# Feed-forward down projection: seven block products for eight in three of four k chunks

## The chip, the cores and the metric

The kernel runs on one core of one Trainium2 chip. The metric is the device time of one launch in microseconds (us): before the change the median of three runs is 2092.68 us (2092.55 to 2092.88). The core has five engines that run side by side, each from a queue of its own in program order, and that meet only through semaphores: PE (TensorE: matrix products; its weight loads are shown apart as PEld), DVE (VectorE), ACT (ScalarE), POOL (GpSimd) and SP (here it only issues DMAs). Matrix products accumulate in PSUM; everything else is worked on in SBUF, 128 partitions wide.

## The reference, cut to what matters

A small network of 256 tokens and width 2048: two attention layers, a layer of mixers, and a gated feed-forward layer with a last norm. The change concerns the feed-forward layer alone:

```
D_FF = 3 * D_MODEL                              # 6144
def conv_ffn(h, w_up, conv_w, w_down):          # h: 256 x 2048, float32
    gate, val = jnp.split(h @ w_up, 2, axis=-1)
    gate = causal_dwconv(gate, conv_w)
    return (jax.nn.gelu(gate) * val) @ w_down   # (256 x 6144) @ (6144 x 2048)
x = rmsnorm(x + conv_ffn(rmsnorm(x, norm2_w), w_up, conv_w, w_down), final_norm_w)
```

Everything is float32. The kernel keeps that precision by splitting each operand of a product into a high part (rounded to the narrow format fp32r that TensorE reads at full rate) and a low part (what is left), and by adding three products: high x high, low x high, high x low.

## The kernel before, in words

The feed-forward layer runs over three groups `g` of 2048 of the 6144 hidden columns (`FFN_GROUPS`). A group has 12 weight panels of 512 columns and 2048 rows: four of the gate, four of the value, and four that multiply the group's gated values back down (the "down" panels, each 512 columns of the result). A panel is four chunks `c` of 512 rows; a chunk's weights are 1 MB.

A chunk passes through four engines. SP loads it into one of four buffers `raw[:, c]` (`load_down`, L338), once DVE has read what lay there (semaphore `lo_ready`). ACT rounds it into `w_hi[:, c % 2]` (`split`, L455, recorded at L453), once PE has used what lay there (`w_used`). DVE subtracts, `w_lo = raw - w_hi` (`split`, L947 to 949). PE then runs 24 products of a down chunk in `deproject` (L1816): for four blocks `k` of 128 rows and two halves `t` of 128 tokens, high tokens x high weights (L1833), low tokens x high weights (L1834), and later high tokens x low weights (L1838). `w_hi` and `w_lo` have two places each, so ACT and DVE run at most two chunks ahead of PE.

The four down panels of a group use the two halves of the PSUM tile `acc` in turn. When a panel is done, DVE adds its bank to the result in `resid` (`add_resid`, L1002). The tokens of the down panels (`ff_gate`, the gated values) are split by POOL, 512 hidden columns after each value panel: a rounding copy (L1700) and a subtraction (L1702), signalled by `ff_split`. That is all that POOL does in this layer. The order on each engine is the order of the code; no scheduler moves anything. The last group's last panel is run in another order (`last_panel`, L1842), so that the final norm can begin early.

Of the kernel before, what the change touches and what calls it, by code (L numbers as in the profile page):

```python
# [42 lines left out]
FFN_GROUPS = 3  # L43

# [69 lines left out]
def program(nc, a):  # L114

    ctx = ExitStack()
    with ctx:
# [23 lines left out]
        sb("apart", [P, APART])  # L141
        with nc.sbuf_tensor("proj", [P, 64, S], F32) as proj:
# [4 lines left out]
        ff_hi, ff_lo = ff_x[:, :, 0, :], ff_x[:, :, 1, :]  # L147
        acc = ctx.enter_context(nc.psum_tensor("acc", [P, 2, 2 * PANEL], F32))
# [37 lines left out]
        gates_mm, gates_x, gates_exp, gates_w, gates_ln, gates_g, gates_cum, gates_ready = (  # L186
            sem(n) for n in ("gates_mm", "gates_x", "gates_exp", "gates_w", "gates_ln", "gates_g", "gates_cum",
                             "gates_ready"))
# [13 lines left out]
        gw_high, gw_low, gates_out, gates_turned = (  # L202
            sem(n) for n in ("gw_high", "gw_low", "gates_out", "gates_turned"))
        ff_conv, ff_gelu, ff_scaled, ff_val, ff_split, final_landed = (
            sem(n) for n in ("ff_conv", "ff_gelu", "ff_scaled", "ff_val", "ff_split", "final_landed"))

# [93 lines left out]
        v_bank = lambda g: acc_bank((1, 0, 2)[g])  # L300

# [21 lines left out]
        def _(sp):  # L323
# [112 lines left out]
            with sp.Fori(0, FFN_GROUPS) as g:  # L436
# [4 lines left out]
                with sp.Fori(0, 4) as q:  # L441
                    load_down(gp + q + 8, down, q * PANEL, g * D)
# [8 lines left out]
        def _(act):  # L451
# [14 lines left out]
            def panel(gp, out, between=None, late=False, flip=0):  # L466


                for c in range(4):
                    if c % 2 == 1 and not (late and c == 1):  # L470
                        low_to(gp, c // 2, out(c // 2), flip)
                    if c < 2:
                        split(gp, c + 2)
                    else:
                        split(gp + 1, c - 2)
# [164 lines left out]
            def mixers(p, c):  # L640
# [3 lines left out]
                if (p, c) == (0, 0):  # L644
                    act.wait_ge(mid_landed, 16 * 8)
                    copy(gw_hi, gate_w).then_inc(gw_high, 1)
                if (p, c) == (0, 3):
                    act.wait_ge(gates_mm, 1)
                    copy(gates_t, aux[0:12, 0, 0:S]).then_inc(gates_out, 1)

                if (p, c) == (1, 2):
                    act.wait_ge(gates_x, 1)
                    f(g_u, g_u, ACT.Exp)
                    f(exp_a_log, a_log, ACT.Exp).then_inc(gates_exp, 1)
                if (p, c) == (1, 3):
                    act.wait_ge(gates_w, 1)
# [3 lines left out]
                    ins.then_inc(gates_ln, 1)  # L660
# [8 lines left out]
                if (p, c) == (4, 0):  # L669
                    act.wait_ge(lru_sig, LRU_B)  # L670
                    act.wait_ge(gates_ready, 1)
# [115 lines left out]
            def ffn():  # L787
# [11 lines left out]
                def val_panel(g, i):  # L799
# [6 lines left out]
                    panel(gp, out, gelu(g, i))  # L806

                def group(g, last=False):
                    with act.Fori(0, 4) as i:
                        gate_panel(g, i)  # L810
                    with act.Fori(0, 4) as i:
                        val_panel(g, i)
                    gp = g * N_FFN + (AT_FFN + 8)
                    if last:
                        last_panels(gp)
                    else:
                        paired(act, 4, lambda i, parity: out_panel(gp + i))

                def last_panels(gp):

                    for i in range(N_OUT - 1):
                        out_panel(gp + i, lambda c: summed_squares(4, gp, i - 1) if c == 1 and i > 0 else None,
                                  last=i == N_OUT - 2)
# [22 lines left out]
                group(0)  # L846
                with act.Fori(1, FFN_GROUPS - 1) as g:
                    group(g)
                group(FFN_GROUPS - 1, last=True)

# [90 lines left out]
        def _(dve):  # L941
# [9 lines left out]
            def panel(gp, out, between=None, before=None, late=False, unfinished=False):  # L951


                for c in range(3 if unfinished else 4):
# [8 lines left out]
                    if c < 2:  # L963
                        split(gp, c + 2)
                    else:
# [244 lines left out]
            def mixers(p, c):  # L1210
# [11 lines left out]
                if (p, c) == (0, 1):  # L1222
                    dve.wait_ge(gw_high, 1)
                    tt(gw_lo, gate_w, gw_hi.bitcast(F32), ALU.subtract).then_inc(gw_low, 1)
# [1123 lines left out]
```

## Time and profile before

| | |
|---|---|
| median of three runs | 2092.68 us |
| span of the profiled execution | 2091.2 us (the 1.5 us to the median lie around the span) |
| PE busy | 2078.1 us, 99% |
| DVE busy | 1315.9 us, 63% |
| ACT busy | 965.4 us, 46% |
| POOL busy | 130.0 us, 6% |
| down panels of group 0 | 1466.46 to 1553.53 us |
| down panels of group 1 | about 1732 to 1819 us |
| down panels of group 2 | about 1998 to 2084 us, the last one in `last_panel` |

A duration on PE overlaps the next one's, since products are pipelined: the pace is read from the starts. A duration on DVE or POOL runs from its start to its end, and holds any time that the instruction was kept waiting after it had started; the idle time ahead of an instruction stands apart in brackets, with the one that ended it.

### The profile page before, as it was taken

Reading aid. Unit: us, or ns where it says so; the run is one execution under the profiler, and the core shown is the slowest. Engines: PE = TensorE matmul, PEld = TensorE weight load, DVE = VectorE, ACT = ScalarE, POOL = GpSimd, SP = SyncE. Lnnn points to the kernel's source line nnn. Section 1 sums busy time; section 2 is a strip of 40 time slices with the busy share of each in tenths; the row PEclk is TensorE's granted clock in tenths of the full one; section 3 lists DMA queues with packets and bytes.
Section 4 is the critical chain, followed back from the end, with each engine's and each line's share of the span. In section 5 each row is a group of like instructions: output and inputs, shape, how many; then the busy total and the mean of one; then the engine's idle time right before and its main releaser. Section 6 shows DMA issues by size and latency. Waiting matters only on the chain.

```text
span 2091.2 us, 28218 instructions
## 1 busy us (share of the span) xinstructions
PE 2078.1 (99%) x11365; PEld 1802.8 (86%) x11365; DVE 1315.9 (63%) x1395; ACT 965.4 (46%) x1022; POOL 130.0 (6%) x78
## 2 busy tenths in 40 slices
PE   9999999999999999999999999999999999999998
PEld 8888888888888888888888888888888888888887
DVE  6666656565556557567788655776546764467655
ACT  6444445444444446544667344355333443343433
POOL 0000000000011000020000200012100121000210
PEclk9999999999999999999999999999999999999999
DMA  9755555656656657645554045555565555556553
GB/s 343 242 181 181 181 164 189 195 182 189 191 174 188 187 168 247 197 154 171 171 184 150 26 166 197 196 181 192 191 201 182 192 191 191 191 189 194 182 200 121
DMA packets 318030, 387.38 MB, mean 185 GB/s; under 512 B 9354, under 2 KB 251483, under 8 KB 317659
## 3 DMA queue, kind: packets, MB, share of 16 engines
q1 hardware_dynamic: 309499, 373.93, 55.2%
q10 hardware_dynamic: 8416, 11.78, 1.6%
q8 instruction: 90, 1.47, 0.3%
q14 instruction: 25, 0.20, 0.0%
HBM read 383.58 MB, written 4.69 MB: 186 GB/s over the span
## 4 chain that ended last, share of the span: by engine, by line
PE 97%; DVE 2%; ACT 1%; issue 0%; DVEq 0%; ACTq 0%
PE acc L1778 39%; PE acc L1788 20%; PE acc L1838 8%; PE acc L1833 8%; PE acc L1834 8%; PE acc L1751 2%; PE acc L1750 2%; PE acc L1755 2%; PE aux L1940 1%; PE aux L1966 1%; PE aux L1951 1%; PE aux L2169 1%; PE aux L1866 1%; PE acc L1719 0%; PE acc L1723 0%
## 5 line engine op out<-in xcount | busy, mean ns | idle before, releaser
L949 DVE TENSOR_TENSOR w_lo<-raw,w_hi 128x2048 fp32r<-128x2048 f32 x343 | 795.2, 2319 | 541.7 <-ACT w_hi L453 541.6
L453 ACT ACTIVATE w_hi<-raw 128x2048 fp32r<-128x2048 f32 (+2 forms) x351 | 663.0, 1889 | 675.3 <-PE acc L1788 314.2
L1778 PE MATMUL acc<-act_x,w_hi 128*128 128x512 f32 x2112 | 510.9, 394 | 0.2 <-ACT w_hi L453 0.2
L1778 PEld LDWEIGHTS acc<-act_x,w_hi 128*128 128x128 f32 x2112 | 390.1, 188 | 77.4 <-issue 0.4
L1778 PE MATMUL acc<-ff_x,w_hi 128*128 128x512 f32 x1536 | 366.6, 391 | 0.0
L1778 PEld LDWEIGHTS acc<-ff_x,w_hi 128*128 128x128 f32 x1536 | 282.4, 188 | 54.7
L1788 PEld LDWEIGHTS acc<-act_x,w_lo 128*128 128x128 f32 x2112 | 270.6, 191 | 10.1
L1788 PE MATMUL acc<-act_x,w_lo 128*128 128x256 f32 x2112 | 274.7, 283 | 0.0
L1788 PEld LDWEIGHTS acc<-ff_x,w_lo 128*128 128x128 f32 x1536 | 196.9, 191 | 7.5
L1788 PE MATMUL acc<-ff_x,w_lo 128*128 128x256 f32 x1536 | 199.4, 283 | 0.0
L1833 PE MATMUL acc<-w_hi,act_x 128*128 128x512 f32 x464 | 181.0, 390 | 0.8 <-DVE act_x L1434 0.8
L1834 PE MATMUL acc<-w_hi,act_x 128*128 128x512 f32 x464 | 180.6, 389 | 0.0
L1838 PE MATMUL acc<-w_lo,act_x 128*128 128x512 f32 x464 | 114.6, 389 | 0.0
L1833 PEld LDWEIGHTS acc<-w_hi,act_x 128*128 128x128 f32 x464 | 87.1, 188 | 19.2 <-DVE act_x L1434 1.2
L1838 PEld LDWEIGHTS acc<-w_lo,act_x 128*128 128x128 f32 x464 | 87.1, 188 | 18.1
L1834 PEld LDWEIGHTS acc<-w_hi,act_x 128*128 128x128 f32 x464 | 87.1, 188 | 17.9
L1833 PE MATMUL acc<-w_hi,ff_x 128*128 128x512 f32 x256 | 100.2, 391 | 0.0
L1834 PE MATMUL acc<-w_hi,ff_x 128*128 128x512 f32 x256 | 99.7, 389 | 0.0
L453 ACT ACTIVATE proj<-acc 128x512 f32<-128x512 f32 x67 | 39.9, 596 | 121.4 <-PE acc L1788 115.8
L1700 POOL CAST act_x<-ff_gate x12 | 38.2, 3184 | 758.3 <-DVE ff_gate L1476 758.3
L996 DVE TENSOR_TENSOR proj<-acc,proj 128x512 f32<-128x512 f32 x66 | 45.5, 690 | 51.5 <-ACT proj L453 51.4
L581 ACT ACTIVATE work<-work,small 128x256 f32<-128x256 f32 (+1 forms) x64 | 29.5, 462 | 104.7 <-DVE small L1110 55.1
(327 smaller groups left out, 1796.2 us busy)
## 6 DMA issues: line engine op xcount, KB each, us to landing
raw<-in_ffn_up SPq DMA_DIRECT2D x96, 1024.0 KB, 5.1
raw<-in_w_in_c SPq DMA_DIRECT2D x64, 1024.0 KB, 5.6
raw<-in_w_in_ab SPq DMA_DIRECT2D x49, 1024.0 KB, 5.1
raw<-in_ffn_down SPq DMA_DIRECT2D x48, 1024.0 KB, 5.0
raw<-in_w_in SPq DMA_DIRECT2D x40, 1024.0 KB, 5.2
raw<-in_w_out_ab SPq DMA_DIRECT2D x16, 1024.0 KB, 5.2
raw<-in_w_out_c SPq DMA_DIRECT2D x16, 1024.0 KB, 5.2
raw<-in_w_out SPq DMA_DIRECT2D x16, 1024.0 KB, 5.0
```

The costliest lines, as they stand in the source:

```text
L453: copy = lambda out, in_, **k: nc.scalar.activation(out, in_, ACT.Copy, **k)
L949: tt(w_lo[:, c % 2], raw[:, c], w_hi[:, c % 2].bitcast(F32), ALU.subtract).then_inc(lo_ready, 1)
L996: tt(out, halves(h ^ flip)[:, :, 0, :], out, ALU.add).then_inc(summed, 1)
L1700: copy(hi, y).then_inc(ff_val, 1)
L1750: mm(out(t), x(act_hi, k, t), w_hi[:, c % 2, k, :], start=(c == 0 and k == 0), stop=False)
L1751: mm(out(t), x(act_lo, k, t), w_hi[:, c % 2, k, :], start=False, stop=False)
L1755: ins = mm(out(t), x(act_hi, k, t), w_lo[:, c % 2, k, :], start=False, stop=(c == 3 and k == QK - 1))
L1778: mm(out(j), wide(w_hi[:, c % 2])[:, k, j * P:(j + 1) * P], x[:, 8 * r + k, :, :].rearrange("p a s -> p (a s)"), start=(r == 0 and k == 0) ...
L1788: ins = mm(out(j)[:, 0:S], wide(w_lo[:, c % 2])[:, k, j * P:(j + 1) * P], x[:, 8 * r + k, 0, :], start=False, stop=(r == 1 and k == 7), sk ...
L1833: mm(out(t), x(hi, k, t), w_hi[:, c % 2, k, :], start=(c == 0 and k == 0), stop=False)
L1834: mm(out(t), x(lo, k, t), w_hi[:, c % 2, k, :], start=False, stop=False)
L1838: ins = mm(out(t), x(hi, k, t), w_lo[:, c % 2, k, :], start=False, stop=(c == 3 and k == QK - 1))
```

## The change

Two neighbouring down panels `2q` and `2q+1` are now worked as a pair, in four units `v` of 512 rows of both panels (2 MB of weights). Five pairs are run so: two in groups 0 and 1, and the first in group 2; the last two panels stay as they were. A unit is a product of two 2x2 block matrices: two halves of 128 tokens, two halves of 256 rows, two panels of 512 columns. In units 0, 1 and 2 it is computed by Strassen's identity (in Winograd's form) with seven block products instead of eight; unit 3 is plain.

For that, POOL forms four sums of token blocks for each of the three row chunks (`sum_tokens`, once per group, then split into high and low parts) and four sums of weight blocks for each fast unit (`sum_weights`, 128 x 1024 elements each). ACT and DVE split seven pieces of 128 x 1024 for a fast unit: three straight from `raw`, four of the sums. The seven products go to seven PSUM banks (four in `aux`, three in `acc`), which stay open over the three units; DVE and ACT combine them at the pair's end. The loops over groups are written out, and eight semaphores of another layer are merged into three (the freed ones are used here).

The diff, cut to its core (SP, ACT, DVE, POOL, PE in turn):

```diff
+UNITS = ((True, 0), (True, 1), (True, 2), (False, 3))
+        def operands(v):
+            one, two = raw[:, 2 * (v % 2)], raw[:, 2 * (v % 2) + 1]
+            return (one[:, 0:2], one[:, 2:4], weight_sum(0), weight_sum(1), weight_sum(2), two[:, 2:4], weight_sum(3))
+        piece_of = lambda w, j: w[:, j // 2 % 2, 2 * (j % 2):2 * (j % 2) + 2]
...
+            def load_pair(g, q):
+                gp = down_panel(g, q)
+                for at in range(8):
+                    h, c = at % 2, at % 4
+                    row = g * D + UNITS[at // 2][1] * PANEL
+                    sp.wait_ge(lo_ready, 4 * gp + at - 3)
+                    sp.dma_start(raw[:, c], down[row:row + PANEL, (2 * q + h) * PANEL:(2 * q + h + 1) * PANEL
+                                                 ].rearrange("(k p) n -> p k n", p=P)).then_inc(raw_landed[c], 16)
...
+                def high_of_piece(g, q, v, j):
...
+                    if j >= 4:
+                        act.wait_ge(sum_used, 6 * u + j - 3)
...
+                    if j in OF_SUM:
+                        act.wait_ge(weights_summed, 4 * u + OF_SUM[j])
+                    ins = copy(piece_of(w_hi, j), operands(v)[j])
...
+                def low_of_piece(g, q, v, j):
+                    if j < LAST_PIECE:
+                        dve.wait_ge(sum_hi, 6 * fast_unit(g, q, v) + j + 1)
+                    else:
+                        dve.wait_ge(hi_ready, unit_begin(g, q, v) + 2)
+                    ins = tt(piece_of(w_lo, j), operands(v)[j], piece_of(w_hi, j).bitcast(F32), ALU.subtract)
+                    if j < LAST_PIECE:
+                        ins.then_inc(sum_lo, 1)
+                    else:
+                        ins.then_inc(lo_ready, 2)
...
+                def down_pair(g, q, then):                       # DVE; `left`, `right`, `pair` are columns
...
+                    tt(resid[:, 0, left], resid[:, 0, left], aux[:, 0, :], ALU.add).then_inc(combined, 1)
+                    tt(both, both, aux[:, 2, :], ALU.add).then_inc(combined, 1)
+                    tt(resid[:, :, right], resid[:, :, right], aux[:, 1, :].unsqueeze(1).broadcast_to([P, NT, PANEL]), ALU.add
+                       ).then_inc(combined, 1)
+                    dve.wait_ge(combined, 6 * n + 2)
+                    tt(both_more, both, aux[:, 3, :], ALU.add).then_inc(combined, 1)
+                    dve.wait_ge(upper_done, n + 1)
+                    dve.wait_ge(combined, 6 * n + 3)
+                    tt(resid[:, 0, pair], resid[:, 0, pair], acc[:, 0, :], ALU.add).then_inc(evacuated, 2)
+                    then()
+                    dve.wait_ge(w_used, 4 * gp + 8)
+                    tt(resid[:, 1, pair], resid[:, 1, pair], acc[:, 1, :], ALU.add).then_inc(evacuated, 2)
...
+            def sum_tokens(g, s):
...
+                tt(one, a21, a22, add).then_inc(tokens_summed, 1)
+                tt(three, a11, a21, sub).then_inc(tokens_summed, 1)
...
+            def sum_weights(g, q, v):
+                gp, u = down_panel(g, q), fast_unit(g, q, v)
+                one, two = 2 * (v % 2), 2 * (v % 2) + 1
+                b11, b21, b12, b22 = raw[:, one, 0:2], raw[:, one, 2:4], raw[:, two, 0:2], raw[:, two, 2:4]
+                pool.wait_ge(raw_landed[one], 16 * (gp + v // 2) + 16)
+                pool.wait_ge(raw_landed[two], 16 * (gp + v // 2) + 16)
+                if u > 0:
+                    pool.wait_ge(sum_lo, 6 * u - 3)
+                tt(weight_sum(0), b12, b11, sub).then_inc(weights_summed, 1)
+                if u > 0:
+                    pool.wait_ge(sum_lo, 6 * u - 2)
+                pool.wait_ge(weights_summed, 4 * u + 1)
+                tt(weight_sum(1), b22, weight_sum(0), sub).then_inc(weights_summed, 1)
+                if u > 0:
+                    pool.wait_ge(sum_lo, 6 * u - 1)
+                tt(weight_sum(2), b22, b12, sub).then_inc(weights_summed, 1)
...
+                tt(weight_sum(3), b21, weight_sum(1), sub).then_inc(weights_summed, 1)
+            for g in range(FFN_GROUPS):
+                for i in range(4):
+                    if i == 3:
+                        sum_weights(g, 0, 0)
+                    split_tokens(g, i)
+                    if i in FAST_K:
+                        sum_tokens(g, FAST_K.index(i))
+                for v in FAST_AT[1:]:
+                    sum_weights(g, 0, v)
+                if g < FFN_GROUPS - 1:
+                    for v in FAST_AT:
+                        sum_weights(g, 1, v)
...
+            def fast_products(g, q, v, x):
...
+                for j, (out, operand) in enumerate(pieces):
...
+                    pe.wait_ge(*((sum_hi, 6 * u + j + 1) if j < LAST_PIECE else (hi_ready, n + 2)))
+                    high, low = piece_of(w_hi, j), piece_of(w_lo, j)
+                    for k in range(2):
+                        mm(out, operand(0, k), high[:, k, :], start=(s == 0 and k == 0), stop=False)
+                        mm(out, operand(1, k), high[:, k, :], start=False, stop=False)
+                    pe.wait_ge(*((sum_lo, 6 * u + j + 1) if j < LAST_PIECE else (lo_ready, n + 2)))
+                    for k in range(2):
+                        ins = mm(out, operand(0, k), low[:, k, :], start=False, stop=(closed and k == 1))
+                    if j < LAST_PIECE:
+                        ins.then_inc(sum_used, 1)
+                    else:
+                        ins.then_inc(w_used, 2)
...
-                deproject(gp + 8, 4 if g < FFN_GROUPS - 1 else 3, act_hi, act_lo,
-                          lambda c: pe.wait_ge(ff_split, 4 * g + c + 1))
+                down_pair(g, 0)
+                if g < FFN_GROUPS - 1:
+                    down_pair(g, 1)
+                else:
+                    deproject(gp + 10, 1, act_hi, act_lo, after_pair=True)
```

On DVE, at the down panels of one group, the program had before a body of one low part per chunk and one addition per panel (L949 is the subtraction, L1002 the addition to `resid`):

```order
L949 TENSOR_TENSOR w_lo<-raw,w_hi 128x2048 x3
L1002 TENSOR_TENSOR resid<-resid,acc 128x2x512
L949 TENSOR_TENSOR w_lo<-raw,w_hi 128x2048 x4
L1002 TENSOR_TENSOR resid<-resid,acc 128x2x512
L949 TENSOR_TENSOR w_lo<-raw,w_hi 128x2048
```

Now the second and third fast unit of a pair, the plain unit and the first additions stand there as follows (L1613 is `low_of_piece`, `work` holds the weight sums, L1622 is the plain unit):

```order
L1613 TENSOR_TENSOR w_lo<-raw,w_hi 128x1024 x2
L1613 TENSOR_TENSOR w_lo<-work,w_hi 128x1024 x3
L1613 TENSOR_TENSOR w_lo<-raw,w_hi 128x1024
L1613 TENSOR_TENSOR w_lo<-work,w_hi 128x1024
L1613 TENSOR_TENSOR w_lo<-raw,w_hi 128x1024 x2
L1613 TENSOR_TENSOR w_lo<-work,w_hi 128x1024 x3
L1613 TENSOR_TENSOR w_lo<-raw,w_hi 128x1024
L1613 TENSOR_TENSOR w_lo<-work,w_hi 128x1024
L1622 TENSOR_TENSOR w_lo<-raw,w_hi 128x2048 x2
L1639 TENSOR_TENSOR resid<-resid,aux 128x512
L1640 TENSOR_TENSOR work<-work,aux 128x512
```

A unit that had two subtractions of 2048 elements has seven of 1024 where it is fast; all of them read two tiles of SBUF, and their order alternates between pieces of `raw` and pieces that POOL has written.

On POOL the whole layer was a loop of two instructions for each value panel:

```order
L1700 COPY act_x<-ff_gate 128x4x256
L1701 ISA
L1702 ISA
L1702 TENSOR_TENSOR act_x<-ff_gate,act_x 128x4x256
```

Now, at the end of the value panels and through the pair, the sums of the first units stand around the split of the last value panel (L1876 and L1878 are the split, L1913 to L1928 the four weight sums):

```order
L1928 TENSOR_TENSOR work<-raw,work 128x1024
L1876 CAST act_x<-ff_gate 128x4x256
L1878 TENSOR_TENSOR act_x<-ff_gate,act_x 128x4x256
L1913 TENSOR_TENSOR work<-raw 128x1024
L1917 TENSOR_TENSOR work<-raw,work 128x1024
L1920 TENSOR_TENSOR work<-raw 128x1024
L1928 TENSOR_TENSOR work<-raw,work 128x1024
L1913 TENSOR_TENSOR work<-raw 128x1024
```

POOL, which did nothing during a down stage but one split, now has twelve sums of 1024 elements in each pair, in the same stretch as DVE's 21 short subtractions.

## Rows read from the trace of the kernel before

**Rows 1.** The page: busy time, and the chain that ended last.

```profile
PE 2078.1 (99%) x11365; PEld 1802.8 (86%) x11365; DVE 1315.9 (63%) x1395; ACT 965.4 (46%) x1022; POOL 130.0 (6%) x78
...
PE 97%; DVE 2%; ACT 1%; issue 0%; DVEq 0%; ACTq 0%
```

**Rows 2.** Timeline of PE, down stage of group 0: start, duration, what, count.

```profile
1466.46 0.40 PE L1833 MATMUL acc<-w_hi,act_x 128*128 128x512 f32 x1
...
1470.12 1.98 PE L1838 MATMUL acc<-w_lo,act_x 128*128 128x512 f32 x8
1471.93 0.39 PE L1833 MATMUL acc<-w_hi,act_x 128*128 128x512 f32 x1
...
1553.53 2.65 PE L1778 MATMUL acc<-ff_x,w_hi 128*128 128x512 f32 x11
```

**Rows 3.** Windows: a stretch of value panels' group, then two down stages; busy us by engine.

```profile
core 0: us, PE busy (x) PEld busy (x) DVE busy (x) ACT busy (x) POOL busy (x), PEclk, DMA share, GB/s
1300.00:1466.50 166.50, 166.50 (x960) 147.18 (x959) 112.88 (x113) 79.11 (x57) 16.74 (x6) 1.00 0.58 189
1466.50:1553.50 87.00, 87.00 (x386) 72.04 (x385) 42.32 (x21) 31.15 (x17) 5.60 (x2) 1.00 0.58 194
```

**Rows 4.** Groups by form on DVE: busy us, mean ns, idle before.

```profile
L949 DVE TENSOR_TENSOR w_lo<-raw,w_hi 128x2048 fp32r<-128x2048 f32 x343 | 795.2, 2319 | 541.7 <-ACT w_hi L453 541.6
L1465 DVE TENSOR_TENSOR ff_gate<-ff_gate,token_scale 128x1024 f32 x12 | 14.6, 1214 | 0.0
L1002 DVE TENSOR_TENSOR resid<-resid,acc 128x1024 f32<-128x1024 f32 x23 | 28.0, 1216 | 16.1 <-PE acc L1838 16.1
```

**Rows 5.** Groups by form on ACT.

```profile
L453 ACT ACTIVATE w_hi<-raw 128x2048 fp32r<-128x2048 f32 x343 | 656.3, 1913 | 675.2 <-PE acc L1788 314.2 <-PE acc L1838 281.3 <-PE acc L1755 62.5
L453 ACT ACTIVATE w_hi<-raw 128x1024 fp32r<-128x1024 f32 x4 | 4.2, 1054 | 0.1
```

**Rows 6.** Groups by form on POOL.

```profile
L1700 POOL CAST act_x<-ff_gate x12 | 38.2, 3184 | 758.3 <-DVE ff_gate L1476 758.3
L1702 POOL TENSOR_TENSOR act_x<-ff_gate,act_x x12 | 28.9, 2406 | 2.2 <-POOL act_x L1700 2.2
...
L1672 POOL TENSOR_TENSOR proj<-proj,work 128x512 f32<-128x512 f32 x3 | 4.2, 1399 | 210.1 <-DVE proj L1340 210.1
L1663 POOL TENSOR_TENSOR work<-work 128x256 f32<-128x256 f32 x4 | 2.8, 732 | 0.1
...
L1660 POOL TENSOR_TENSOR work<-proj 128x1020 f32<-128x1020 f32 x1 | 1.9, 1886 | 0.0
L1660 POOL TENSOR_TENSOR work<-work 128x762 f32<-128x762 f32 x1 | 1.5, 1451 | 0.0
```

**Rows 7.** Timeline of POOL around 918 us.

```profile
918.35 1.89 POOL L1660 TENSOR_TENSOR work<-proj 128x1020 f32<-128x1020 f32 x1
920.30 2.13 POOL L1659 COPY work<-work 128x6 f32<-128x6 f32 x1
```

**Rows 8.** Timeline of DVE in the same stretch.

```profile
918.45 3.93 DVE L949 TENSOR_TENSOR w_lo<-raw,w_hi 128x2048 fp32r<-128x2048 f32 x1 [0.32 <-ACT w_hi L453]
```

**Rows 9.** Timeline of all engines in the last value panel of group 0.

```profile
1450.20 2.40 POOL L1702 TENSOR_TENSOR act_x<-ff_gate,act_x  x1 [0.18 <-POOL act_x L1700]
...
1451.91 2.84 DVE L949 TENSOR_TENSOR w_lo<-raw,w_hi 128x2048 fp32r<-128x2048 f32 x1 [2.79 <-ACT w_hi L453]
...
1458.98 2.08 PE L1788 MATMUL acc<-ff_x,w_lo 128*128 128x256 f32 x16
```

**Rows 10.** DMA issues: tensor, queue, count, KB each, median us to landing.

```profile
raw<-in_ffn_down SPq DMA_DIRECT2D x48, 1024.0 KB, 5.0
...
raw<-in_w_in_ab SPq DMA_DIRECT2D x4, 512.0 KB, 8.9
```

**Rows 11.** Windows, a stage of short products; the third column from the right is the granted clock.

```profile
1140.00:1150.00 10.00, 8.75 (x67) 7.96 (x66) 9.45 (x27) 6.53 (x11) 4.47 (x4) 1.00 0.26 99
```

**Rows 12.** Windows, the end of the kernel, after the last product.

```profile
2084.00:2086.00 2.00, 0.04 (x1) 0.00 (x0) 1.44 (x3) 1.02 (x3) 0.00 (x0) 1.00 0.00 0
2086.00:2088.00 2.00, 0.00 (x0) 0.00 (x0) 1.11 (x3) 0.94 (x1) 0.00 (x0) 0.90 0.23 86
2088.00:2091.00 3.00, 0.00 (x0) 0.00 (x0) 0.00 (x0) 0.00 (x0) 0.00 (x0) 0.50 0.76 292
```

More of the change, by code:

```diff
@@ L464, in low_to, with panel @@
                 copy(out, halves(h ^ flip)[:, :, 1, :]).then_inc(low_copied, 1)
-            def panel(gp, out, between=None, late=False, flip=0):
+            def panel(gp, out, between=None, late=False, flip=0, tail=None):
                 for c in range(4):
@@ new lines, in down_pair @@
+                def down_pair(g, q, then):
+                    n = 2 * g + q
+                    for v, (fast, _) in enumerate(UNITS):
+                        if fast:
+                            for j in range(4 if v == 0 else 0, LAST_PIECE + 1):
+                                high_of_piece(g, q, v, j)
+                        else:
+                            for h in range(2):
+                                high_of_plain(g, q, v, h)
+                    act.wait_ge(sum_used, 6 * (fast_unit(g, q, LAST_FAST)) + 1)
+                    if n > 0:
+                        act.wait_ge(combined, 6 * n)
+                    copy(both, aux[:, 0, :]).then_inc(first_copied, 1)
+                    then()
@@ L844, in last_panels @@
                         act.dma_start(a["out"][t * P:(t + 1) * P, LEFT], resid[:, t, LEFT]).then_inc(stored, 16)
[L846 to L849, printed above, removed]
+                for g in range(FFN_GROUPS):
+                    group(g, last=g == FFN_GROUPS - 1)
             act.dma_start(flat_proj[:, 48 * S - NK:49 * S], a["x_begun"]).then_inc(x_begun_landed, 16)
@@ L949, in split, with panel @@
                 tt(w_lo[:, c % 2], raw[:, c], w_hi[:, c % 2].bitcast(F32), ALU.subtract).then_inc(lo_ready, 1)
-            def panel(gp, out, between=None, before=None, late=False, unfinished=False):
+            def panel(gp, out, between=None, before=None, late=False, unfinished=False, tail=None):
                 for c in range(3 if unfinished else 4):
@@ L1497, in down, with begin_pair, begin_panel @@
+                def begin_pair(g, q):
+                    for j in range(4):
+                        low_of_piece(g, q, 0, j)
+                def begin_panel(gp):
+                    for c in range(2):
+                        split(gp, c)
                 def down(g, last=False):
@@ L1814, in out_part, with deproject @@
                     ins.then_inc(w_used, 1)
[L1816 removed]
+            def deproject(gp0, n, hi, lo, ready=None, between=None, order=range(4), begun=0, after_pair=False):
                 for i in range(n):
@@ new lines, in plain_products @@
+            def plain_products(g, q, v, x):
+                n, last = unit_begin(g, q, v), v == len(UNITS) - 1
+                first = not any(not fast for fast, _ in UNITS[:v])
+                for h in range(2):
+                    out = lambda t: acc[:, t, h * PANEL:(h + 1) * PANEL]
+                    pe.wait_ge(hi_ready, n + 1 + h)
+                    for rows in ((0,), (1,)) if last and h == 1 else ((0, 1),):
+                        for k in range(QK):
+                            for t in rows:
+                                mm(out(t), x(act_hi, k, t), w_hi[:, h, k, :],
+                                   start=(first and h == 1 and t == 1 and k == 0), stop=False)
+                                mm(out(t), x(act_lo, k, t), w_hi[:, h, k, :], start=False, stop=False)
+                        if rows[0] == 0:
+                            pe.wait_ge(lo_ready, n + 1 + h)
+                        for k in range(QK):
+                            for t in rows:
+                                ins = mm(out(t), x(act_hi, k, t), w_lo[:, h, k, :], start=False,
+                                         stop=(last and k == QK - 1))
+                        if rows == (0,):
+                            ins.then_inc(upper_done, 1)
+                    ins.then_inc(w_used, 1)
```

272 lines of the change are left out of this document (207 added, 65 removed).

## The prediction, made before the change was run

> **What bounds the kernel now.** I read the page first. PE is busy 99% of the span and makes 97% of the chain that ended last [rows 1]: the time is the sum of PE's products, and the other engines only have to keep up. The timeline of PE gives the pace in the stage that is changed. The first down product of group 0 starts at 1466.46, the second chunk at 1471.93, and the next group's first product at 1553.53 [rows 2]. That is 16 chunks of 24 products in 87.07 us: 5.44 us a chunk, 0.2267 us a product, without a gap. The 0.39 us that a product shows is its length in the pipeline and not its pace.
>
> The windows then say how much room the others have there: of 87.0 us DVE works 42.3, ACT 31.2 and POOL 5.6 [rows 3]. It looks like plenty. The question is whether this room can be used by DVE and POOL at the same time, and for that the timelines around a meeting of the two are read below.
>
> **What PE saves.** A fast unit has 7 blocks of 6 products, 42, where the same work had 48. At 0.2267 us that is 9.52 us for 10.88. There are 15 such units (three in each of five pairs): 90 products, 20.4 us. Were nothing else to change, the span would be 2070.8 us.
>
> **What DVE is given, by itself.** Seven subtractions of 1024 elements a unit. A tensor-tensor instruction of that size takes 1.21 us [rows 4], so 8.5 us a unit, below PE's 9.52: alone, it would just fit. The additions at a pair's end (three of 1024 and one of 512 that read PSUM first, later ones from SBUF) stand behind the plain unit's subtractions, beside PE's 10.9 us of plain products; I cost them at nothing. Without that cover they would be some 1.2 us for each of six or so, 7 us a pair.
>
> **What ACT is given.** Seven roundings of 1.05 us [rows 5], 7.4 us a unit: hidden. One wait is new. The plain unit's first rounding (1.91 us) must wait until PE has used the sixth piece of the unit ahead, and PE then has only the seventh piece left, 6 x 0.2267 = 1.36 us: about 0.6 us a pair.
>
> **What POOL is given, and what that does to DVE.** Four sums of 1024 elements a unit. The nearest row is the flat sum of 1020 elements, 1.89 us; below it lies 762 elements at 1.45, above it the split's subtraction of 1024 in four strips, 2.41 [rows 6]. I take 1.89, since the weight sums are flat too, and keep 1.45 and 2.41 as ends.
>
> The price is not POOL's own time. At 918.35 POOL starts that sum; at 918.45 DVE starts a subtraction from two tiles of SBUF that otherwise takes 2.32 [rows 4], and it takes 3.93 [rows 8]: 1.6 us more, nearly all that was left of the sum. POOL's next instruction, a copy of six elements, then takes 2.13 [rows 7], until DVE is done. At 1451.91 the same: 2.84, where the other sum ran until 1452.60 [rows 9]. So a DVE instruction with both inputs in SBUF and a POOL instruction wait for one another whole; they don't share. All 21 short subtractions of a pair are of that kind.
>
> How long POOL needs is also where a page of the Trainium skill speaks. "GPSIMD Engine Reference", section "Performance versus the Vector engine", gives 4497 ns for a sum of 2048 float32 elements, some 2.6 cycles for each; by that a sum of 1024 would be an estimate of 2.25 us. The row of 1020 elements at 1.89 is shorter. The sum below goes by the row; by the page it would be 60 x 0.36 = 22 us longer.
>
> **The sum.** A fast unit on DVE, when all four sums meet a subtraction: 8.5 + 4 x 1.6 = 14.9 us, and PE waits for it, since its 9.52 us are less. PE can't run ahead either: a piece's low products need its low part, and there are places for four pieces. A pair: 3 x 14.9 + 10.88 + 0.6 = 56.2 us, for two panels at 43.5: 12.7 us longer. Five pairs: +63 us, PE's saving included.
>
> Two corrections. In the first pair of each group POOL's split of the last value panel falls into the pair (a copy, of whose 3.18 us most was spent waiting in the one case, and 2.41): some 3 us of DVE waiting, three times, +9. In the second pair of groups 0 and 1 the first unit's loads are only issued when the third fast unit ahead has been read (`lo_ready`), so that its sums start late, in the plain unit. A load takes 5.0 us to land, and up to 8.9 where several are queued [rows 10]: within the plain unit's 10.9. Its first two sums meet no subtraction (-2 x 1.6, twice), but later pieces wait for the third and fourth sum in turn; I take -1.5 for each, -3. In all +69: a span of 2160.2, and with the 1.5 us that lie around it a median of about 2162.
>
> **Other edits, at nothing.** The token sums add to POOL, in each of three value panels, four sums of 256 (0.73 each), two copies and two sums of 512 (at most 1.40 each) to the split's 5.6 [rows 6]: 14 us of a value panel's 22.3, and DVE meets those as well. But there the low part that ended at 1454.75 was only used at 1458.98 [rows 9], 4.2 us later, and one instruction of POOL takes at most 2.4 of this. Were that cover gone, nine panels would lose up to 2.4 us each, 22 in all. The written-out loops and the merged semaphores keep order and waits; the page shows no issue time on the chain (0%) [rows 1] that they could shorten. The end of the kernel is as it was.
>
> **The rivals.**
> *The sums hide.* POOL runs a unit ahead and meets DVE only when DVE would be idle. For it: in the down stage DVE has been idle for half of the time [rows 3], and a sum needs only data that lie there. Against it: both engines now have more work than PE's time; 21 subtractions and 12 sums of a pair are 25.4 + 22.7 = 48 us, and PE needs 39.5. If half the sums met nothing: 69 - 30 x 1.6 = +21, 2114. If DVE and POOL did not hinder each other at all, PE would be the bound again, with 0.6 us a pair at the plain unit and some 1 us at each pair's start: -20.4 + 8 = -12, about 2080, faster; between 2072 and 2085. It decides from the point where a fast unit has fewer than 1.4 meetings of its four: 8.5 + 1.4 x 1.6 = 10.7, and 3 x 10.7 + 10.88 + 0.6 is the 43.5 of before. The meetings at 918 and 1451 us [rows 7 to 9] speak against it.
> *The sums are longer than the flat row*, 2.41 us as the split's: 60 x 0.52 = +31, 2193.
> *PE's clock falls.* With PE waiting over a third of a fast unit (9.52 of 14.9 us worked), between pieces, it could go from its upper to its lower level (2.4 to 1.2 GHz). A product would then take 0.453 us, a fast unit 19.0 and a plain one 21.8, a pair 78.9: +35.4 x 5 = 177, about 2270. In a stage where PE was busy 8.75 of 10 us, with 67 short products, it stays at 1.00 [rows 11]; at the kernel's end, with no product left, it falls to 0.50 [rows 12]. "TensorE: Matmul & The Clock Gate" of the Trainium skill, Part 1, says that the clock follows how busy PE has been of late. The stretch of 8.75 in 10 us is less busy than full and kept it; none of before is as idle as a fast unit would be.
>
> **How the numbers follow.** Nearly all sums meet (2140 to 2180): 0.62. About half of them meet (2100 to 2140): 0.14. Longer sums (2180 to 2200): 0.11. The clock falls: 0.03. No hindrance, faster: 0.08; something between, within 0.2% (4 us, about what a measurement of this kernel tells from no change): 0.02. The likeliest gives 2162. The range 2105 to 2200 leaves out the faster case, the clock, and the lower edge of the half-met case. So faster 0.08, same 0.02, slower 0.90.
>
> **What would show it.** In the profile after: PE's share falls to about 95%, with some 90 us of idle ended by DVE's low parts (L1613); the groups put L1613 well above its 1.21 us, about 2.1 on the mean, bimodal near 1.2 and 2.8; POOL's sums (L1913 to L1928) stand at more than 1.89, up to 2.8; a fast unit lasts 12 to 19 us, the down stage of group 0 about 114 us for 87; the value panels keep their 22.3 us, and the clock stays at 1.00 there. Were L1613 near 1.2 us throughout, the mechanism is wrong; were PE's products further apart than 0.23 us without a wait, it is the clock.

## The result, and the profile after

The changed kernel takes 2191.66 us (median of four runs, 2190.39 to 2192.02), the kernel before 2092.72 beside it: 1.0471 times as long, 95% interval 1.0456 to 1.0486, or 99 us more. I had forecast 2162 with a range of 2105 to 2200: the sign and the mechanism came, but the loss is 99 us where 69 were worked out.

The page of the changed kernel, busy times and the chain, against [rows 1]:

```profile
PE 2081.4 (95%) x11275; PEld 1784.4 (81%) x11275; DVE 1530.5 (70%) x1500; ACT 1016.5 (46%) x1100; POOL 427.3 (20%) x210
...
PE 83%; DVE 10%; POOL 4%; issue 2%; ACT 2%; DVEq 0%; ACTq 0%; POOLq 0%
```

PE has 90 products fewer and yet as many busy microseconds: ahead of a wait the last product shows its whole 0.39 us (its pace is 0.23), and the two behind the wait show 0.73 for 0.62. DVE and POOL are on the chain now. The list of PE's waits (us in total, times, longest) names what it waits for:

```profile
PE aux L2119 <- DVE w_lo L1613: 55.9, 30, 5.3
PE acc L2119 <- DVE w_lo L1613: 35.2, 26, 1.7
PE acc L2136 <- ACT w_hi L493: 3.8, 5, 0.8
```

That is 91.1 us for low parts of fast units; before, such waits were 0.8 us in all. The windows of group 0's down stage, in the columns of [rows 3]: the first pair's three fast units, its plain unit, the second pair's fast units, five of their microseconds, and then the next group's eight gate and value panels:

```profile
1466.40:1520.40 54.00, 32.93 (x127) 22.36 (x127) 49.55 (x22) 22.31 (x22) 42.89 (x14) 1.00 0.24 86
1520.40:1531.40 11.00, 10.97 (x49) 9.12 (x50) 9.81 (x8) 4.19 (x4) 5.79 (x3) 1.00 0.92 345
1531.40:1580.40 49.00, 32.86 (x128) 23.82 (x126) 46.55 (x25) 21.80 (x21) 31.40 (x10) 0.97 0.27 92
1545.00:1550.00 5.00, 3.40 (x9) 2.73 (x10) 5.00 (x4) 1.06 (x1) 3.30 (x1) 0.66 0.00 0
1591.40:1769.50 178.10, 178.10 (x1025) 157.40 (x1024) 128.30 (x119) 72.59 (x52) 53.97 (x31) 1.00 0.58 190
```

In the fast units DVE is busy 49.6 of 54.0 us, and PE 32.9: the bound has changed engine. The plain unit runs at PE's pace. The whole stage goes from 1466.4 to 1591.4, 125 us for 87. The gate and value panels keep 22.3 us each at a clock of 1.00, though POOL now works 54 us beside eight of them.

The groups by form (busy us, mean ns, idle before), of the two forms of the low part on DVE and of the four weight sums on POOL, against [rows 4, 6]:

```profile
L1613 DVE TENSOR_TENSOR w_lo<-work,w_hi 128x1024 fp32r<-128x1024 f32 x60 | 137.6, 2321 | 2.8 <-ACT w_hi L493 2.3
L1613 DVE TENSOR_TENSOR w_lo<-raw,w_hi 128x1024 fp32r<-128x1024 f32 x45 | 106.9, 2402 | 5.1 <-ACT w_hi L493 5.1
```

```profile
L1920 POOL TENSOR_TENSOR work<-raw 128x1024 f32<-128x1024 f32 x15 | 50.4, 3358 | 4.6 <-DVE w_lo L1613 4.6
L1928 POOL TENSOR_TENSOR work<-raw,work 128x1024 f32<-128x1024 f32 x15 | 50.2, 3349 | 5.8 <-DVE w_lo L1613 5.8
L1913 POOL TENSOR_TENSOR work<-raw 128x1024 f32<-128x1024 f32 x15 | 48.1, 3206 | 42.5 <-DMA raw<-in_ffn_down 30.8 <-DVE w_lo L1613 11.8
L1917 POOL TENSOR_TENSOR work<-raw,work 128x1024 f32<-128x1024 f32 x15 | 43.5, 2897 | 2.1
```

Such means say that both are slowed; how, only the timelines show, of DVE and then of POOL in the first pair (start, duration):

```profile
1500.76 3.41 DVE L1613 TENSOR_TENSOR w_lo<-raw,w_hi 128x1024 fp32r<-128x1024 f32 x1
1504.09 3.41 DVE L1613 TENSOR_TENSOR w_lo<-work,w_hi 128x1024 fp32r<-128x1024 f32 x1
1507.42 1.21 DVE L1613 TENSOR_TENSOR w_lo<-raw,w_hi 128x1024 fp32r<-128x1024 f32 x1
```

```profile
1499.90 3.19 POOL L1917 TENSOR_TENSOR work<-raw,work 128x1024 f32<-128x1024 f32 x1
1503.04 3.38 POOL L1920 TENSOR_TENSOR work<-raw 128x1024 f32<-128x1024 f32 x1
1507.58 3.32 POOL L1928 TENSOR_TENSOR work<-raw,work 128x1024 f32<-128x1024 f32 x1 [1.16 <-DVE w_lo L1613]
```

The two engines take turns. The low part that starts at 1504.09 ends at 1507.50, 1.1 us after the sum's end at 1506.42: it stood for the sum's time and then ran its own 1.2. Where a low part starts ahead of the next sum, it takes 1.21 (1507.42), and the sum behind it waits in turn (1507.58). A sum whose start is free takes 2.40 (the shortest of L1917 is 2395 ns, of L1913 2409), and 3.36 where a low part comes between.

### The profile page after: what moved, and what is told of

Same layout as the page of the kernel before. It is cut to its first block, busy times and chain, and to the rows that moved or that the text cites. A ratio compares the mean times of both kernels' runs of the same rounds, so it can differ in the third digit from the quotient of the medians.

```text
span 2190.1 us, 28168 instructions
## 1 busy us (share of the span) xinstructions
PE 2081.4 (95%) x11275; PEld 1784.4 (81%) x11275; DVE 1530.5 (70%) x1500; ACT 1016.5 (46%) x1100; POOL 427.3 (20%) x210
## 4 chain that ended last, share of the span: by engine, by line
PE 83%; DVE 10%; POOL 4%; issue 2%; ACT 2%; DVEq 0%; ACTq 0%; POOLq 0%
PE acc L2017 36%; PE acc L2027 19%; DVE w_lo L1613 8%; PE acc L2077 4%; PE acc L2072 4%; PE acc L2073 4%; PE acc L1990 2%; PE acc L1989 2%; PE acc L1994 2%; PE aux L2247 1%; PE aux L2273 1%; PE acc L2136 1%; ACT w_hi L493 1%; PE acc L2138 1%; PE acc L2143 1%
## 5 line engine op out<-in xcount | busy, mean ns | idle before, releaser
L1057 DVE TENSOR_TENSOR w_lo<-raw,w_hi 128x2048 fp32r<-128x2048 f32 x303 | 711.5, 2348 | 421.8 <-ACT w_hi L493 421.7
L493 ACT ACTIVATE w_hi<-raw 128x2048 fp32r<-128x2048 f32 (+2 forms) x366 | 652.2, 1785 | 637.1 <-PE acc L2027 314.7
L2017 PEld LDWEIGHTS acc<-ff_x,w_hi 128*128 128x128 f32 x1536 | 282.4, 188 | 54.7
L2027 PEld LDWEIGHTS acc<-act_x,w_lo 128*128 128x128 f32 x2112 | 270.6, 191 | 10.1
L1818 POOL TENSOR_TENSOR work<-work 128x320 f32<-128x320 f32 x16 | 27.6, 1724 | 707.1 <-DMA work<-scratch_rpb_rows 707.1
L1613 DVE TENSOR_TENSOR w_lo<-work,w_hi 128x1024 fp32r<-128x1024 f32 x60 | 137.6, 2321 | 2.8 <-ACT w_hi L493 2.3
L1876 POOL CAST act_x<-ff_gate 128x1024 fp32r<-128x1024 f32 x12 | 15.5, 1288 | 518.4 <-DVE ff_gate L1586 518.4
L1613 DVE TENSOR_TENSOR w_lo<-raw,w_hi 128x1024 fp32r<-128x1024 f32 x45 | 106.9, 2402 | 5.1 <-ACT w_hi L493 5.1
L493 ACT ACTIVATE w_hi<-work 128x1024 fp32r<-128x1024 f32 x60 | 62.2, 1056 | 84.7 <-POOL work L1920 20.0
L2119 PE MATMUL aux<-w_lo,ff_s 128*128 128x512 f32 x90 | 31.5, 432 | 46.8 <-DVE w_lo L1613 46.8
L2077 PE MATMUL acc<-w_lo,ff_x 128*128 128x512 f32 x256 | 63.4, 390 | 0.8 <-DVE w_lo L1057 0.8
```

Source lines behind the costliest of these rows:

```text
L493: copy = lambda out, in_, **k: nc.scalar.activation(out, in_, ACT.Copy, **k)
L1057: tt(w_lo[:, c % 2], raw[:, c], w_hi[:, c % 2].bitcast(F32), ALU.subtract).then_inc(lo_ready, 1)
L1613: ins = tt(piece_of(w_lo, j), operands(v)[j], piece_of(w_hi, j).bitcast(F32), ALU.subtract)
L2017: mm(out(j), wide(w_hi[:, c % 2])[:, k, j * P:(j + 1) * P], x[:, 8 * r + k, :, :].rearrange("p a s -> p (a s)"), start=(r == 0 and k == 0) ...
L2027: ins = mm(out(j)[:, 0:S], wide(w_lo[:, c % 2])[:, k, j * P:(j + 1) * P], x[:, 8 * r + k, 0, :], start=False, stop=(r == 1 and k == 7), sk ...
L2077: ins = mm(out(t), x(hi, k, t), w_lo[:, c % 2, k, :], start=False, stop=(c == 3 and k == QK - 1))
```

## The experiments

All times stand beside runs of the kernel before on the same chip, at 2092.7 to 2092.9 us. e1 to e3 ask whether the sums are the cause, e4 to e6 why the loss is 30 us larger than forecast, and e7 to e11 what is left to gain.

**e1 and e2: the sums shorter.** Every weight sum is formed over 16, then over 512, of its 1024 elements; the rest of the places keeps old values, so the weights of these products are not the true ones.

```diff
+def part(v): return v[:, 0, 0:16]          # e2: v[:, 0, :]
-tt(weight_sum(0), b12, b11, sub)
+tt(part(weight_sum(0)), part(b12), part(b11), sub)     # and so the other three
```

> The kernel after, with each of the 60 weight sums on POOL over 16 of its 1024 elements (the rest of the sums is left out); instructions, waits and their order are the same. Theory (a POOL sum and a DVE subtraction wait for one another whole, so the price is the sum's length): the subtractions fall to about 1.2 us, a fast unit to PE's 9.5 us, and the time to 2080 to 2086, below the kernel before. Rival 1 (the price is the chain load, sum, rounding, subtraction, with its semaphore hops, whatever a sum's length): the time stays above 2150. Rival 2 (seven products in other banks run slower on PE): a fast unit stays above 11 us with no wait shown on PE.

> The same with each weight sum over 512 of its 1024 elements. Theory: a sum of some 1.0 us (504 elements took 1.03) adds 0.9 instead of 2.2 to the subtraction that it meets: 60 x 1.3 = 78 less than the kernel after, 2114 (2095 to 2130), on a line between the tiny and the whole sums. Rival 1: as the kernel after, 2190. A threshold (DVE has room up to about one meeting a unit, and only then PE waits) would show as less than half of the distance between tiny and whole sums.

Measured: e1 2088.76 us (ratio 0.998, 0.9971 to 0.999), e2 2126.75 (1.0162, 1.0142 to 1.0182). The time of e2 lies in the expected range, that of e1 above its 2080 to 2086. In e1 PE waits for low parts only 8.4 us in all, and a fast unit lasts 9.52 us, 1478.39 to 1487.91. So the whole loss hangs on the length of the sums; and even without them the seven products give 4 us, not 20: beside those 8.4 us, the most of which come where the first low parts meet the split of the last value panel, the plain unit's first rounding costs 0.7 to 0.8 us five times. At each of these 13 waits PE loses some 0.3 us more than the list shows, since products no longer overlap there: from a pair's first product to the plain unit's it takes 32.23 us (30.96 in a second pair) for the 28.56 of three fast units. Over the five pairs that is 15.8 of the 16.3 us that are missing. The row of e1's waits:

```profile
PE aux L2122 <- DVE w_lo L1613: 8.4, 8, 1.7
```

**e3: the sums on DVE.** `sum_weights` moves line by line from POOL to DVE, ahead of the low parts that use it (in a pair's first unit, behind the two low parts that need no sum).

```diff
 # down_pair on DVE, ahead of low_of_piece(g, q, v, j) of a fast unit
+sum_weights(g, q, v)
 # POOL, behind the token splits
-sum_weights(g, q, v)
```

> The kernel after, with the four weight sums of a unit moved from POOL to DVE, right ahead of the unit's subtractions; POOL keeps the tokens. DVE then has 11 instructions of 1.17 us a unit, 12.9, and meets nothing: less than the 17 us that seven subtractions and four meetings take now, though DVE does more work. Theory: a pair 3 x 12.9 + 10.9 + 0.6 = 50.2 for 43.5, so 2093 + 34 + some 9 at the starts of the pairs = 2136 (2120 to 2145). Rival (DVE was late because of its own work, not because of POOL): more work on DVE makes it slower than 2192.

Measured: 2155.2 us (1.03, 1.0283 to 1.0318). By form, a sum and a low part on DVE:

```profile
L1641 DVE TENSOR_TENSOR w_lo<-work,w_hi 128x1024 fp32r<-128x1024 f32 x60 | 79.8, 1368 | 5.3 <-ACT w_hi L493 5.3
L1623 DVE TENSOR_TENSOR work<-raw 128x1024 f32<-128x1024 f32 x15 | 18.3, 1218 | 0.0
```

A sum takes 1.22 us there, and the low parts fall to 1.37 and 1.33 on the mean: 12.7 us a unit (1537.00 to 1549.68), near the 12.9 expected. DVE with all of the work is faster than two engines that take turns. The whole is 10 us above the expected range. I put that excess down to PE: the four sums in a lump make its gaps longer (up to 3.8 us), and the clock falls, as windows of e3 show (third column from the right). No run takes the two apart.

```profile
1466.00:1490.00 24.00, 16.43 (x58) 12.39 (x58) 23.83 (x21) 11.09 (x11) 5.20 (x2) 0.87 0.24 87
1490.00:1510.00 20.00, 17.65 (x70) 14.03 (x69) 16.41 (x15) 9.69 (x10) 0.00 (x0) 0.90 0.33 111
```

**e4: six forms of a sum, in the kernel before.** POOL gets 24 subtractions in each down stage whose results nobody reads, four of each form (`idle` is a tile of its own, of 4096 elements; POOL's loop over the value panels is written out for it):

```diff
+tt(idle[:, 0:1024], idle[:, 1024:2048], idle[:, 2048:3072], sub)    # L1708: inputs 1024 apart
+tt(idle[:, 0:1020], idle[:, 1024:2044], idle[:, 2048:3068], sub)    # L1709: 1020 elements
+tt(idle[:, 0:1024], idle[:, 1025:2049], idle[:, 1024:2048], sub)    # L1710: one element apart
+...                                  # L1711: 4 x 255, as L1710; L1713: 1032 apart; L1714: one input twice
```

> The kernel before, with 24 POOL subtractions in each group's down stage on a tile of their own that nobody reads, in six forms: 1024 flat, 1020 flat, 1024 with both inputs in one tile one element apart, four rows of 255 in one tile, 1024 with the inputs 8 elements off the power of two, 1024 with one tile as both inputs. No semaphore ties them to DVE. Theory: DVE's subtractions of 2048 in the down stage rise from 2.29 to as much as 4.6 us and POOL's are lengthened too; DVE has some 4 us of room a chunk, so the time stays within 0.2% of before (2089 to 2097). Rival (what delayed DVE were data, not the engine POOL): the subtractions stay at 2.29. On the size: if the count decides, 1020 flat takes 1.9 us and 1024 flat 2.4; if the operands do, 1020 flat takes 2.4 and a form with both inputs in one tile 1.9.

Measured: 2101.18 us (1.0041, 1.0027 to 1.0056), outside of what was expected. Group 0's down stage keeps its length (1466.14 to 1553.21) although DVE's low parts go from 2.3 to 3.09 us there, since DVE has room. The 8 us are at the end, where the last panel leaves none: PE waits 5.6 us there. Four of the forms in e4's trace (ns: shortest, median, longest):

```profile
L1708 POOL TENSOR_TENSOR idle<-idle x12: 2390/4320/4437, 1474.0 to 2071.3; 128x1024 f32<-128x1024 f32 x12
L1709 POOL TENSOR_TENSOR idle<-idle x12: 2387/4324/4336, 1478.5 to 2074.6; 128x1020 f32<-128x1020 f32 x12
L1710 POOL TENSOR_TENSOR idle<-idle x12: 1889/3819/3822, 1481.0 to 2079.0; 128x1024 f32<-128x1024 f32 x12
L1714 POOL TENSOR_TENSOR idle<-idle x12: 1895/2756/3827, 1491.3 to 2085.7; 128x1024 f32<-128x1024 f32 x12
```

The shortest of each is the sum that met nothing. 1020 elements or 1024 make no difference; where the inputs lie does: 1.89 us for two inputs at one place or one element apart, 2.39 for inputs some 1024 apart (L1713, 1032 apart, 2400). The flat row of 1020 in [rows 6] that I had taken as the nearest is of the first kind: it adds to a row the same row, shifted by one element. The weight sums are of the second.

**e5: the last additions later.** In the trace after, PE's longest wait stands at the start of the second pair; three additions of the first pair are in front of a low part on DVE there:

```profile
1539.24 1.21 DVE L1650 TENSOR_TENSOR resid<-resid,acc 128x1024 f32<-128x1024 f32 x1
1540.38 1.76 DVE L1652 TENSOR_TENSOR resid<-resid,work 128x512 f32<-128x512 f32 x1
1542.06 3.35 DVE L1656 TENSOR_TENSOR resid<-resid,work 128x1024 f32<-128x1024 f32 x1
1545.34 1.21 DVE L1613 TENSOR_TENSOR w_lo<-work,w_hi 128x1024 fp32r<-128x1024 f32 x1
```

```profile
1546.61 1.22 PE L2119 MATMUL aux<-w_lo,ff_s 128*128 128x512 f32 x2 [5.33 <-DVE w_lo L1613]
```

```diff
 # down_pair on DVE, pair 0 of groups 0 and 1: the last two additions to resid
-tt(resid[:, 0, right], resid[:, 0, right], both, ALU.add)
-tt(row, row, both_more..., ALU.add)
 # down_pair, pair 1: behind low_of_piece(g, 1, 0, j) for j = 4, 5, 6
+last_additions(g, 0)
```

> The first pair's last two additions (1.76 and 3.35 us on DVE in the trace after) stand behind the low parts of the second pair's first unit instead of between its fourth and fifth, in groups 0 and 1. Theory (they are not hidden: PE waits 5.3 us behind them at that place): PE's wait there goes from 5.3 us to under 1.5, group 0's down stage from 125.1 to about 120, the whole 8 to 10 us less than after, about 2183 (2178 to 2187). Rival (the low parts are late there anyhow, since the sums meet them): the wait moves to the next low parts and the time stays at 2190 to 2193.

Measured: 2191.95 us (1.0472, 1.0458 to 1.0486): nothing. My theory fell. The same stretch of DVE in e5:

```profile
1539.30 1.21 DVE L1662 TENSOR_TENSOR resid<-resid,acc 128x1024 f32<-128x1024 f32 x1
1540.43 2.28 DVE L1613 TENSOR_TENSOR w_lo<-work,w_hi 128x1024 fp32r<-128x1024 f32 x1
1542.64 3.40 DVE L1613 TENSOR_TENSOR w_lo<-raw,w_hi 128x1024 fp32r<-128x1024 f32 x1
1545.97 3.40 DVE L1613 TENSOR_TENSOR w_lo<-work,w_hi 128x1024 fp32r<-128x1024 f32 x1
1549.29 0.68 DVE L1628 TENSOR_TENSOR resid<-resid,work 128x512 f32<-128x512 f32 x1
1549.89 3.40 DVE L1632 TENSOR_TENSOR resid<-resid,work 128x1024 f32<-128x1024 f32 x1
```

The sums that had met the additions now meet the low parts, and a low part pays the same 2.2 us for one. PE's wait of 5.33 became waits of 1.48, 1.66, 1.68 and 3.39. Where two engines take turns throughout, a wait's place says which instruction stood there, not what would be gained without it.

**e6: sums from near inputs.** Each sum takes one block twice, so that its inputs lie at one place; the true sums are left out.

```diff
-tt(weight_sum(0), b12, b11, sub)
+tt(weight_sum(0), b12, b12, sub)      # and so the other three
```

> Each weight sum takes one block twice (x - x), so both of its inputs lie in one place; the true sums are left out, their count, size, order and waits stay. Theory (the size of a sum was the mis-sized term): an unhindered sum takes 1.89 us instead of 2.40, the mean of the low parts L1613 falls from 2.32/2.40 to about 2.0, and 60 x 0.5 = 30 us go: about 2162 (2155 to 2170). Rival (each meeting costs DVE's own 1.2 us and more, whatever the sum's length): 2185 to 2192. Second rival (two equal addresses change how the sum hinders DVE altogether): below 2140.

Measured: 2162.33 us (1.0332, 1.0316 to 1.0347). One of the four sums (ns: shortest, median, longest):

```profile
L1920 POOL TENSOR_TENSOR work<-raw x15: 1893/2870/2876, 1469.7 to 2083.1; 128x1024 f32<-128x1024 f32 x15
```

A sum that meets nothing takes 1.89 us, one that meets a low part 2.87. Group 0's first pair lasts 59.4 us (1466.26 to 1525.69), the second 54.2 (to 1579.84). With e1 and e2 there are four lengths of a free sum: 0.22, 1.30, 1.89 and 2.40 us give 2088.8, 2126.8, 2162.3 and 2191.7 us. From the third to the fourth, 60 sums that are 0.51 longer cost 29.3 us, 0.96 us for each us of sum; from the first to the second it is 0.59, I take it because a part hides while DVE needs less than PE's 9.52.

**e7 and e10: one or two fast units.** Only chunk 0, or chunks 0 and 2, of a pair by seven products; sums on POOL.

```diff
-UNITS = ((True, 0), (True, 1), (True, 2), (False, 3))
+UNITS = ((True, 0), (False, 1), (False, 2), (False, 3))     # e10: ((True, 0), (False, 1), (True, 2), (False, 3))
```

> Only chunk 0 of a pair by seven products, chunks 1 to 3 plain; sums on POOL. Theory (a fast unit behind plain ones finds its four sums partly done, since PE is not behind DVE when it starts; it costs less than the third of a pair's 19 us): 5 units save 6.8 us of PE and lose some 4 us each, 2100 to 2115, about 2107. Rival (every fast unit costs the same, 99 / 15 = 6.6 us): 2092.7 + 33 = 2126.

> Chunks 0 and 2 of a pair by seven products, 1 and 3 plain; sums on POOL. Theory (DVE and POOL work one behind the other, and the stage lasts as long as the sum of the two where that is above PE's own time): a pair of after is 21 x 1.21 + 2 x 2.3 + 12 x 2.4 + 4 us of additions that can't run beside a sum = 62.8, measured 62.5 on the mean of group 0's; with two fast units 14 x 1.21 + 4 x 2.3 + 8 x 2.4 + 4 = 49.3, 5.8 us a pair over the 43.5 of before: about 2122 (2115 to 2135). Rival (each fast unit costs a third of what three cost): 2092.7 + 66 = 2159.

Measured: e7 2109.08 us (1.0078, 1.0063 to 1.0094), as expected; e10 2148.1 (1.0264, 1.0248 to 1.028), nearer to its rival. In e10 the first fast unit of group 0 lasts 18.5 us (1466.19 to 1484.69), the second 14.8 (1495.59 to 1510.36), and the plain unit between them keeps its 10.9. The room that DVE has in a plain unit is not passed on; I take it that the places for weights are why, since they let it run two chunks ahead and no more, but no run changes their number. So the sum of both engines' work over a pair is no bound that is reached; each fast unit is to be reckoned by itself.

**e8: one fast unit, sums on DVE.** The edit of e7 in the kernel of e3.

```diff
-UNITS = ((True, 0), (True, 1), (True, 2), (False, 3))
+UNITS = ((True, 0), (False, 1), (False, 2), (False, 3))
```

> Only chunk 0 by seven products, and its sums on DVE. Theory (12.7 us of DVE for a fast unit against 9.5 of PE, so 3.2 us short, of which the plain units around it give some back, since DVE needs 4.6 of their 10.9): 2090 to 2105, about 2099. Rival (a lump of DVE work holds PE as it did with three units, 62 / 15 = 4.2 us each): 2114.

Measured: 2117.7 us (1.0122, 1.0107 to 1.0138), near the rival and slower than e7. On POOL the sums of a lone fast unit run ahead, beside a plain one; on DVE they stand in the queue in front of the low parts that PE needs (PE waits 16.9 us for these, 13.1 in e7). The difference lies in the second pairs, whose fast unit lasts 16.3 us here and 12.5 in e7; in the first pairs, where no plain unit stands ahead, both last 14.9.

**e9 and e11: the fast unit third.** Chunks 0 and 1 are plain, chunk 2 fast; the waits and first products follow; ACT's first rounding behind a fast unit is done in two halves. e11 also works the three pieces that need no sum first.

```diff
+UNITS = ((False, 0), (False, 1), (True, 2), (False, 3))
 # high_of_plain on ACT, behind a fast unit
+act.wait_ge(sum_used, 6 * u - 1)
+copy(w_hi[:, h, 0:2], raw[:, 2 * (v % 2) + h, 0:2])
 act.wait_ge(sum_used, 6 * u)
+copy(w_hi[:, h, 2:4], raw[:, 2 * (v % 2) + h, 2:4]).then_inc(hi_ready, 1)
 # e11: operands of the seven pieces
+return (one[:, 0:2], one[:, 2:4], two[:, 2:4], weight_sum(0), weight_sum(1), weight_sum(2), weight_sum(3))
```

> One fast unit of a pair, the third (chunk 2) instead of the first, and the plain unit's first rounding behind it in two halves. Theory (DVE and POOL together have 8.5 + 3 x 4.6 + 4 x 2.4 = 31.9 us of work and some 7 of additions in a pair in which PE has 42.2, so the loss with the fast unit first is one of place: its low parts meet the last panel's split or the last pair's additions; third, its sums are formed beside the plain units ahead): PE waits for low parts under 1 us a pair, the 5 x 1.36 = 6.8 us that PE saves stay, 2086 to 2089, about 2087; faster than before by 0.2 to 0.3%. Rival (a fast unit costs DVE and POOL the same wherever it stands): as with the fast unit first, 2105 to 2112.

> As with the fast unit third, and its three pieces that need no weight sum are worked first, the sums' pieces behind them. Theory (what is left there is PE's wait of 0.5 to 0.7 us per fast unit, 2.8 in all, for the low parts of pieces that wait for a sum; 6 products later, 1.36 us, the sum is there): no wait of PE for L1615 over 0.2 us, 2 to 3 us less than with the fast unit third, 2088 to 2090, about 2088.8; faster than before by 4 us. Rival (the sums are delayed by the same time, since they meet the low parts that now come ahead of them): 2091, no change.

Measured: e9 2091.31 us (2091.19 to 2091.58), e11 2091.23 (2091.01 to 2091.62), the kernel before 2092.8 (2092.46 to 2092.99 over both); both ratios 0.9993, 0.9984 to 1.0002. Of the versions that leave nothing out these alone end below both kernels, 1.5 us below the one before; their runs and those of before don't overlap, but the interval holds 1. The 2086 to 2089 expected of e9 were missed. Against e7 18 us came back, and the rounding's wait is gone; that wait was 3.8 us of e7, so the place, which changed together with it, is most of the 18, though no run has the one without the other. What is left in e9, and then in e11, is a wait of PE in every fast unit, so that one lasts 10.1 to 10.6 us for 9.52:

```profile
PE aux L2117 <- DVE w_lo L1615: 2.8, 5, 0.7
```

```profile
PE acc L2117 <- DVE w_lo L1615: 2.8, 5, 0.7
```

In e11 the wait is as long, before a piece that needs no sum at all: its low part takes 3.10 us (1489.81) behind the fourth sum, which starts at 1488.43. The rival was right here: it is the turn-taking, not the sum's lateness. POOL's four sums last from 1476.85 to 1491.42 in e9, 14.6 us for 9.6, with DVE's low parts between them.

## Why the prediction was right, and where not

**The bound and the mechanism**: right. PE's 9.52 us for a fast unit stand in e1; DVE and POOL take turns; PE waits 91 us for L1613 ("some 90 us"), its share is 95%; the panels keep 22.3 us and the clock 1.00. Of the 60 sums 56 are lengthened; the four that stand at 2.40 are the first two of each second pair (1525.47 and 1528.03 in group 0), just those forecast to meet nothing. The meetings are not spread evenly: the fast units of the first pair last 18.5, 23.3 and 12.3 us, where 14.9 each and 19 at most were forecast; in the second all seven low parts are held, since POOL is already at the sums of the next. "The sums hide", the rival that made it faster, is what e1 shows with the sums all but gone, and nothing else.

**The size of a sum**: this step failed. "I take 1.89, since the weight sums are flat too": flatness was not what made that row short. A sum of two blocks takes 2.40, and a meeting adds 2.2 to a low part (1.21 to 3.41), not 1.6; the forecast signs of 2.8 us for a held low part and a held sum, and of "about 114 us" for the stage, were short by it (3.4 and 125). The next row, L1702 at 2.41 [rows 6], was the right one: its two inputs lie apart, as its two names show, where the row of 1020 names one tile. So the time came to the rival "the sums are longer than the flat row", 2193 against 2191.66, to which I had given 0.11; the range held because it reached that far. e6 puts the 1.89 into the kernel and finds the rest of the sum right: a met low part takes 2.91, 1.7 more, and 2162.33 us stand for the forecast 2162, pairs of 59.4 and 54.2 us for 59.2 (56.2 + 3) and 54.7 (56.2 − 1.5). The Trainium skill, "GPSIMD Engine Reference", section "Performance versus the Vector engine", had given by estimate 2.25 us for 1024 elements. The measured 2.40 is nearer to that than the row I went by; the 22 us that I set aside with it would have made 2184.

**Additions at nothing**: not so at the place, where PE waits 5.33 us behind three of them and the granted clock is 0.66 in the five microseconds from 1545, between its two levels of 1.2 and 2.4 GHz: the four products that follow the wait's own two are 0.43 us apart instead of 0.23. But no separate loss: moved (e5), they change nothing, and with 1.89 in the sums the second pair comes out without them.

**The rounding of the plain unit**: right, 0.6 forecast a pair and 3.8 us in five waits measured.

**The clock**: the rival did not come: 0.997 over the span. The Trainium skill, "TensorE: Matmul & The Clock Gate", Part 1, lets the clock follow how busy PE has been; the waits of up to 1.7 us between pieces left it at 1.00 in the first pair, and in the pairs it fell only around the wait of 5.33 and its like in group 1. e3 lost more to it (0.87 and 0.90).

**Token sums, written-out loops, merged semaphores**: at nothing, as forecast; the value panels show no wait, though the token split's subtraction there went from 2.4 to 4.06 us on the mean; the copy ahead of it went from 3.18 to 1.29, so that both together are no longer than before.

## What to carry to other kernels

Before POOL takes work off DVE, look in a timeline for one stretch in which both read SBUF: if their instructions stretch by each other's length, the work is added and not shared, and the same sums were cheaper on DVE itself (1.22 us for 2.40). Choose the nearest row by what its operands are and where they lie, not by its size and shape alone; a row that names one tile for two inputs can be of another kind. Where helpers run ahead, the place of a lone fast unit among plain ones decides (2109 first; 2091 third, with its rounding in two halves), and a saving of 1.36 us a pair needs every wait around it to be below that.

## What was not expected of the hardware

A subtraction of 1024 float32 elements on POOL takes 1.89 or 2.39 us, by whether its two inputs lie at one place or some 1024 elements apart (e4, six forms, 12 each; why, no run here tells). DVE's additions that read PSUM are not held up by POOL's sums as those are that read SBUF alone: beside the sums L1650 (`resid` and `acc`) takes 1.21 us, and L1656 (`resid` and `work`) 3.35; in e4 the additions of the same kind as L1650 that run beside an idle sum take 1.21 to 1.22.
